# One inference pass of two transformer blocks: four dense projections of the second block made as seven block products each

## The edit

The groups `qnorm`, `conv` and `om` (16 groups, 4 chunks) leave `dense`. Their four chunks become seven block products each and share one helper with the four merge chunks: chunks 0 to 3 are products 0 to 27, the merge chunks 28 to 55. Chunk 0, the banded queries, is made before the banded attention; products 7 to 27 stand beside its steps. The token sums take the place of `x`, which is stored to memory after the norm and loaded again after the last product; so POOL makes them before the attention. Weight sums of chunks 0 to 3 are made by POOL too, one of them in place. The roots of the query norm, before a product with a matrix of ones and a reciprocal of 128x512 for each of four groups, are now made with tokens on partitions (16 columns for two groups), and PE spreads them back over the head features. The gate rows, the scans and the gate columns stand ahead of the attention instead of beside it. Two small inputs are loaded with a different semaphore.

```diff
         G2 += [("knorm", b + 1, 0), ("va2", b + 1, 0), ("va2", b + 1, 1)]
-        G2 += [("qnorm", b + 2, c) for c in range(4)]
-        BESIDE = len(G2)
-        G2 += [("conv", b + 3, c) for c in range(4)] + [("conv", b + 4, c) for c in range(4)]
-        G2 += [("om", b + 5, c) for c in range(4)]
...
         def beside(a):
-            n, steps = 2 * (len(G2) - BESIDE), len(PAIRS) + 3
-            return [(BESIDE + q // 2, q % 2) for q in range(n * a // steps, n * (a + 1) // steps)]
+            steps = len(PAIRS) + 3
+            return range(7 + 21 * a // steps, 7 + 21 * (a + 1) // steps)
...
+        def side_bank(n):
+            if n < 7:
+                return 4 + n % 4
+            return 4 + n % 2 if n < 28 else 5 if n < 42 else 4 + (n - 42) % 4
+
+        X_KEPT = [48 if i == 1 else 32 for i in range(NT)]
+        CONV_AFTER = {11: 0, 12: 1, 14: 2, 15: 3, 18: 4, 19: 5, 20: 6, 21: 7}
...
+            def side_h_sum(n, a, b):
+                pool.wait_ge(x_load[n], X_KEPT[n])
+                pool.tensor_tensor(side_h[n], a, b, ALU.subtract).then_inc(t_sums, 1)
                 pool.wait_ge(t_sums, 37 + n)
 
+            def side_w_sums(c):
+                wv = ring_view(C_SIDE + c, KT, 512)
                 a11, a12, a21, a22 = (wv[:, 4 * k:4 * k + 4, 256 * n:256 * n + 256] for n in range(2) for k in range(2))
+                s1_, s2_, s4_ = early_w + [a12] if c < 4 else gate_w[(c - 4) // 3]
+                pool.wait_ge(ring_load[(C_SIDE + c) % 2], 16 * ((C_SIDE + c) // 2 + 1))
+                if c not in (0, 4, 7):
+                    pool.wait_ge(side_prod, 7 * c - 1)
                 pool.tensor_tensor(s1_, a21, a22, ALU.add).then_inc(w_sums, 1)
                 pool.wait_ge(w_sums, 64 + 4 * c + 1)
                 pool.tensor_tensor(s2_, s1_, a11, ALU.subtract).then_inc(w_sums, 1)
                 pool.wait_ge(w_sums, 64 + 4 * c + 2)
+                if c < 4:
+                    pool.wait_ge(side_prod, 7 * c + 2)
                 pool.tensor_tensor(s4_, a12, s2_, ALU.subtract).then_inc(w_sums, 1)
+                pool.wait_ge(side_prod, 7 * c + 3)
                 pool.tensor_tensor(s1_, a11, a21, ALU.subtract).then_inc(w_sums, 1)
                 pool.wait_ge(w_sums, 64 + 4 * c + 4)
...
+            pool.wait_ge(turn_evac, turned_by(T_N1, NT - 1))
+            side_h_sum(0, b12, b11)
+            side_h_sum(1, b22, side_h[0])
+            side_h_sum(2, b22, b12)
+            side_h_sum(3, side_h[1], b21)
+            for c in range(4):
+                side_w_sums(c)
             pool.wait_ge(pv_done, N_UNITS1 + NT)
             pool.wait_ge(scan_done, 1)
+            for c in range(4, 7):
+                side_w_sums(c)
             pool.wait_ge(num_done, 8)
             pool.wait_ge(wexp_done, 56)
+            side_w_sums(7)
...
+            def side_product(n):
+                c, name = n // 7, PRODUCTS[n % 7]
+                bank = side_bank(n)
+                use_chunk(C_SIDE + c)
+                wv = ring_view(C_SIDE + c, KT, 512)
+                w_s = early_w + [wv[:, 4:8, 0:256]] if c < 4 else gate_w[(c - 4) // 3]
+                if name == "P1":
+                    lhs, rhs = wv[:, 0:4, 0:256], hT[:, 0:4, 0:256]
+                    group(bank, side_kept, 2 * c + 1)
+                elif name == "P5":
+                    lhs, rhs = w_s[0], side_h[0]
+                    pe.wait_ge(w_sums, 64 + 4 * c + 1)
+                    pe.wait_ge(t_sums, 37)
+                    group(bank, side_kept, 2 * c + 2)
+                else:
+                    if name == "P2":
+                        lhs, rhs = wv[:, 4:8, 0:256], hT[:, 4:8, 0:256]
+                    elif name == "P6":
+                        lhs, rhs = w_s[1], side_h[1]
+                        pe.wait_ge(w_sums, 64 + 4 * c + 2)
+                        pe.wait_ge(t_sums, 38)
+                    elif name == "P3":
+                        lhs, rhs = w_s[2], hT[:, 4:8, 256:512]
+                        pe.wait_ge(w_sums, 64 + 4 * c + 3)
+                    elif name == "P7":
+                        lhs, rhs = w_s[0], side_h[2]
+                        pe.wait_ge(w_sums, 64 + 4 * c + 4)
+                        pe.wait_ge(t_sums, 39)
+                    else:
+                        lhs, rhs = wv[:, 4:8, 256:512], side_h[3]
+                        pe.wait_ge(t_sums, 40)
+                    group(bank, side_read, 7 * c + SIDE_READ[name])
+                for j in range(2):
+                    for k in range(4):
+                        ins = pe.matmul(ps[:, bank, 256 * j:256 * j + 256], lhs[:, k, j * P:(j + 1) * P], rhs[:, k, :],
+                                        start=(j == 0 and k == 0), stop=(j == 1 and k == 3))
+                ins.then_inc(side_prod, 1)
...
+                    sp.wait_ge(turn_src, 4 * NORM[T_N1] + NT)
+                    for i in range(NT):
+                        sp.dma_start(x_dram[i * P:(i + 1) * P, :], x[:, i, :]).then_inc(x_load[i], 16)
...
+                    sp.wait_ge(side_read, 56)
+                    for i in range(NT):
+                        sp.wait_ge(x_load[i], X_KEPT[i])
+                        sp.dma_start(x[:, i, :], x_dram[i * P:(i + 1) * P, :]).then_inc(x_load[i], 16)
...
+            def pair_sums(pair, bank):
+                pe.wait_ge(sq_done, 2 * pair + 3)
+                group(bank, hstd_done, pair + 2)
+                for q in range(2):
+                    for i in range(NT):
+                        ins = pe.matmul(ps[:, bank, 8 * q + 2 * i:8 * q + 2 * i + 2],
+                                        stage[:, 0, 512 * q + i * P:512 * q + (i + 1) * P], ones[:, 0:P:64],
+                                        start=True, stop=True)
+                ins.then_inc(ssb_done, 1)
+
+            def spread_roots(pair, banks):
+                pe.wait_ge(pair_roots, pair + 1)
+                for q, bank in enumerate(banks):
+                    group(bank, qkn_done, 2 * pair + q + 2)
+                    for i in range(NT):
+                        for h in range(2):
+                            at = 16 * pair + 8 * q + 2 * i + h
+                            ins = pe.matmul(ps[64 * h:64 * h + 64, bank, i * P:(i + 1) * P],
+                                            hrs[:, at:at + 1].broadcast_to([P, 64]), ident[:, :], start=True, stop=True)
+                    ins.then_inc(roots_spread, 1)
+
+            side_product(0)
+            gate_rows_out()
+            for n in range(1, 6):
+                side_product(n)
+            pair_sums(0, 2)
+            side_product(6)
+            spread_roots(0, (7, 2))
+            gate_columns()
...
+                    for n in beside(a):
+                        side_product(n)
+                    if a == 0:
+                        pair_sums(1, 7)
+                    if a == 1:
+                        spread_roots(1, (6, 7))
...
+            def pair_recip(pair):
+                dve.wait_ge(hstd_done, pair + 2)
+                dve.reciprocal(hrs[:, 16 * pair:16 * pair + 16], hstd[:, 16 * pair:16 * pair + 16]).then_inc(pair_roots, 1)
+
+            def query_norm(c, bank):
+                dve.wait_ge(roots_spread, c + 1)
+                dve.scalar_tensor_tensor(out=qT[:, c, :], in0=qT[:, c, :], scalar=gqk[:, 0:1], in1=ps[:, bank, :],
+                                         op0=ALU.mult, op1=ALU.mult).then_inc(qkn_done, 1)
...
+            def side_post(n):
+                c, name = n // 7, PRODUCTS[n % 7]
+                first, fifth, acc_, both_ = side_tmp[c]
+                out_ = side_out[c]
+                bank = ps[:, side_bank(n), :]
+                at = 7 * c
+                if name in ("P1", "P5"):
+                    return
+                dve.wait_ge(side_prod, n + 1)
+                if name == "P2":
+                    dve.wait_ge(side_kept, 2 * c + 1)
+                    dve.tensor_tensor(out_[:, 0:2, 0:256], wide(first), wide(bank), ALU.add).then_inc(side_read, 1)
+                elif name == "P6":
+                    dve.wait_ge(side_kept, 2 * c + 2)
+                    if c:
+                        dve.wait_ge(side_read, at)
+                    dve.tensor_tensor(acc_, first, bank, ALU.add).then_inc(side_read, 1)
+                    dve.wait_ge(side_read, at + 2)
+                    dve.tensor_tensor(both_, acc_, fifth, ALU.add).then_inc(side_read, 1)
+                elif name == "P3":
+                    dve.wait_ge(side_read, at + 3)
+                    dve.tensor_tensor(out_[:, 0:2, 256:512], wide(both_), wide(bank), ALU.add).then_inc(side_read, 1)
+                elif name == "P7":
+                    dve.tensor_tensor(acc_, acc_, bank, ALU.add).then_inc(side_read, 1)
+                    dve.wait_ge(side_read, at + 5)
+                    dve.tensor_tensor(out_[:, 2:4, 256:512], wide(acc_), wide(fifth), ALU.add).then_inc(side_read, 1)
+                else:
```

(130 more changed lines are left out.)

329 lines of the change are left out of this document (81 added, 248 removed).

## The program it belongs to

```python
h = rmsnorm_2(x, norm1_g[l])
proj = h @ w_in[l]
qa, ka, va, qm, km, vm, om, gm, mg = split_cols(proj, IN_SPLITS)
ya = windowed_gqa(qa, ka, va, ...)      # q = rmsnorm_2(q per head of 64, q_gain) * 64 ** -0.5, a band of 3 x 128 keys
ym = mlstm_branch(qm, km, vm, om, gm, ...)   # a centred convolution of width 5 over qm and km, silu, scan, * sigmoid(om)
gates = jax.nn.sigmoid(mg + merge_b[l])
u = gates[..., :D_MODEL] * (ya @ w_branch_attn[l]) + gates[..., D_MODEL:] * (ym @ w_branch_mlstm[l])
x = x + u @ w_out[l]
x = x + hier_moe(rmsnorm_2(x, norm2_g[l]), ...)   # 32 experts, two per token
```

## Baseline

| what | value |
|---|---|
| time, median of 3 runs | 1690.46 us (1690.29 to 1691.58) |
| the profiled execution: its own time, and its span | 1692.13 us, 1690.3 us |
| PE busy, share of the span | 1632.5 us, 97% |
| DVE busy | 737.7 us, 44% |
| ACT busy | 387.9 us, 23% |
| POOL busy | 192.7 us, 11% |
| chain that ended last, by engine | PE 87%, DMA 8%, DVE 2%, SyncE's queue 1%, issue 1% |
| HBM read, written | 306.99 MB, 15.73 MB |

### Its profile

How to read it: one execution, slowest core, us unless ns; L and a number is a source line. 1 busy time by engine, 2 the same in 40 slices (tenths; PEclk the granted TensorE clock), 3 DMA queues, 4 the chain that set the end, 5 groups by cost and what they waited for, 6 DMA issues and landing times.

```text
span 1690.3 us, 18090 instructions
## 1 busy us (share of the span) xinstructions
PE 1632.5 (97%) x7006; PEld 947.7 (56%) x7006; DVE 737.7 (44%) x1526; ACT 387.9 (23%) x823; POOL 192.7 (11%) x206
## 2 busy tenths in 40 slices
PE   8999999999999999999999999999999999998986
PEld 4444454578888888875444678644533333333332
DVE  3387786455444634451676256334512121121111
ACT  4443663510000000021365224101411111110110
POOL 1000000000000000010000424114022222221211
PEclk9999999999999999999999999999999999999998
DMA  5531114030221222322111111736899999999995
GB/s 188 125 75 50 51 50 147 3 112 0 100 91 59 100 100 91 107 65 101 50 50 50 51 50 51 225 109 249 345 361 419 416 418 417 423 412 419 421 417 214
DMA packets 74850, 303.63 MB, mean 180 GB/s; under 512 B 13005, under 2 KB 14162, under 8 KB 62092
## 3 DMA queue, kind: packets, MB, share of 16 engines
q1 hardware_dynamic: 64144, 287.40, 43.3%
q0 software_dynamic: 9872, 12.91, 3.7%
q10 hardware_dynamic: 748, 2.15, 0.3%
HBM read 306.99 MB, written 15.73 MB: 191 GB/s over the span
## 4 chain that ended last, share of the span: by engine, by line
PE 87%; DMA 8%; DVE 2%; SPq 1%; issue 1%; ACT 0%; POOL 0%; POOLq 0%; DVEq 0%; ACTq 0%
PE ps L1203 11%; PE ps L1247 11%; PE ps L1652 10%; PE ps L1071 9%; PE ps L1344 7%; PE ps L1491 6%; PE ps L1669 5%; DMA W<-in_w_expert_up 5%; PE ps L1107 3%; PE ps L1067 3%; PE ps L1530 3%; PE ps L1556 3%; DMA yT<-in_w_expert_up 2%; PE ps L1355 2%; PE ps L1126 1%; SPq L764 1%
## 5 line engine op out<-in xcount | busy, mean ns | idle before, releaser
L3004 DVE SCALAR_TENSOR_TENSOR smb<-smb,ptb,ps 64x512 f32<-64x512 f32 x34 | 38.3, 1125 | 278.3 <-ACT smb L2126 278.3
L1071 PE MATMUL ps<-W 128*128 128x512 f32 (+1 forms) x336 | 149.3, 596 | 1.3 <-ACT W L1789 1.3
L1652 PE MATMUL ps<-W,cmask 128*64 128x512 f32 x480 | 132.2, 606 | 4.4 <-DMA W<-in_w_expert_up 2.1
L1652 PE MATMUL ps<-W,gb 128*64 128x512 f32 x480 | 131.1, 607 | 3.7 <-DMA W<-in_w_expert_up 3.7
L1344 PE MATMUL ps<-W 128*128 128x512 f32 x272 | 122.3, 599 | 1.9 <-DVE yT L2644 1.9
L1203 PE MATMUL ps<-yT,W 128*128 128x256 f32 x512 | 113.0, 379 | 0.0
L1669 PE MATMUL ps<-W,ptb 128*64 128x512 f32 x464 | 107.7, 606 | 2.2 <-DVE ptb L3010 2.2
L1247 PE MATMUL ps<-W,mix 128*128 128x256 f32 x496 | 108.5, 379 | 0.0
L1203 PEld LDWEIGHTS ps<-yT,W 128*128 128x128 f32 x512 | 97.4, 190 | 13.1
L1071 PEld LDWEIGHTS ps<-W 128*128 128x128 f32 (+1 forms) x336 | 61.2, 188 | 74.7 <-issue 72.9
L1247 PEld LDWEIGHTS ps<-W,mix 128*128 128x128 f32 x496 | 94.3, 190 | 12.7
(11 more groups left out here) (479 smaller groups left out, 2433.7 us busy)
## 6 DMA issues: line engine op xcount, KB each, us to landing
W<-in_w_expert_up SPq DMA_DIRECT2D x26, 2048.0 KB, 31.8
W<-in_w_expert_down SPq DMA_DIRECT2D x24, 2048.0 KB, 33.3
W<-in_w_expert_gate SPq DMA_DIRECT2D x23, 2048.0 KB, 30.9
W<-in_w_in SPq DMA_DIRECT2D x16, 2048.0 KB, 7.8
W<-in_w_up SPq DMA_DIRECT2D x8, 2048.0 KB, 8.1
W<-in_w_down SPq DMA_DIRECT2D x8, 2048.0 KB, 7.7
W<-in_w_out SPq DMA_DIRECT2D x4, 2048.0 KB, 7.8
yT<-in_w_expert_down SPq DMA_DIRECT2D x4, 2048.0 KB, 35.0
```

Of the source, the lines that this page charges most:

```text
L1071: ins = pe.matmul(ps[0:n, bank, :], wv[:, k, j * P:j * P + n], hT[:, k, :], start=(k == 0), stop=(k == KT - 1))
L1652: ins = pe.matmul(ps[64 * part:64 * part + 64, 2, :], xsT[s][:, k, :], w[part][:, k, :], start=(k == 0), stop=(k == KT - 1))
```

## A guess before measuring

PE was taken to bound the attention, DMA the experts. Terms -15.3 - 4.2 + 7.5 + 3 + 6 + 1.5 + 3 - 2 gave -0.5 us; the forecast was 1689.5 us, 8 times in 10 between 1684 and 1697.

## Timing with the edit

Change in run time: +1.1%.

The changed kernel takes 1708.88 us (median of 4 runs, 1708.41 to 1709.25), the kernel before 1690.45 us beside it: a ratio of 1.011, with a 95% interval from 1.0098 to 1.0121, so 18.4 us slower. The profiled execution of the changed kernel took 1708.70 us and spans 1706.9 us, 16.6 us more than the span before; the traces can explain those 16.6 us.

What follows compares the result with a forecast made beforehand.

Steps and rivals of the forecast that it cites:

- the term for the attention: Beside the attention: DVE over nine tenths full where the convolutions lie, so PE should wait about 3 us there.
- The way to the other side: Attention: DVE, slowed beside POOL's sums, paces the steps; PE waits 10 us rather than 3, giving 1697 us.
- The saving by block products: PE: 16 dense groups of 115.1 us replaced by 224 block matmuls of 99.8 us, saving 15.3 us.
- the roots' matmuls: Added on PE: 7.5 us for spreading the roots, and perhaps 3 us for 16 narrow sums of squares.
- the products with ones: Four products with ones leave PE in the query norm, saving 4.2 us.
- The spreading: Spreading the roots on PE: 32 matmuls of 128 columns, 64 records at about 0.12 us, adding 7.5 us.
- The narrow sums: Added on PE: 16 narrow sums of squares, perhaps 3 us.
- the 9 us forecast for the whole: PE's work over the whole kernel falls by about 9 us.
- 6 us of wait for the gate rows: Ahead of the attention: rows some 14 us behind the first value group, PE's other work about 9 us; 6 us wait.
- 1.5 us for the roots: Roots for the first steps of the attention add perhaps 1.5 us.
- x to memory and back: Storing and reloading x, 2 MB each way, falls where DMA is not full and costs nothing.
- What is saved ahead moves the end by as much: Experts' DMA stream, full at 418 GB/s, starts when earlier work is done, so savings ahead move the end equally.

## Afterwards

### Why the prediction was wrong

The prediction was 1689.5 us, between 1684 and 1697 us, with slower by over 0.2% held the least likely. (Its own sum, -0.5 us from the 1690.46 us of before, gives 1690.0 us.) The measured time is 1708.9 us.

**The main cause.** POOL (GpSimd) makes the weight sums of three of the four chunks beside the banded attention, in 12 sums of 128x1024 of about 2.4 us, ten of them in the attention itself and two just ahead of it. Where such a sum overlaps a DVE operation with two SBUF inputs, or the softmax scaling from SBUF to SBUF, the DVE operation stands until the sum is over: a convolution operation of 0.75 us took 2.7 us. DVE was busy 100.1 us in the 138.8 us of the attention instead of 82.3 us in 126.5 us, PE waited 15.9 us there instead of 3.0 us, and its granted clock fell to a mean of 0.94. With those 12 sums cut to eight columns, and nothing else changed in the program (its results are then other numbers), the attention took 118.1 us: 20.7 us less than with them, and 8.4 us less than before the change. Of the 20.7 us, 12.3 us were waits, and 8.4 us were the same matmuls at a lower clock (PE busy 122.9 us with the sums, 114.5 us without them). Put the other way round, 12 sums of that size whose results went unused, beside the attention of the old kernel cost it 8.0 us (ratio 1.0048, interval 1.0031 to 1.0064).

This is as the Trainium skill has it ("SBUF — State Buffer", section "Who interferes with whom"): GpSimd has no SBUF ports of its own but shares DVE's second pair, a DVE instruction with two SBUF inputs contends with a GpSimd instruction that reads SBUF, one with at most one SBUF input outside the modes that use both ports does not, and the one that comes second is blocked altogether. The trace agrees in both halves: the operations that stood (convolution steps, the sum of two columns, the softmax scaling) have two SBUF inputs or, the scaling, go from SBUF to SBUF over 256 or 384 columns, while the combining operations that read one input from PSUM and began in a sum took 0.69 us, against 0.68 us elsewhere; the combining of the same size with both inputs in SBUF took 2.31 us at 818.07 us, in a sum, and 0.69 us outside of one, and an operation on a single SBUF column, at 845.44 us in the middle of a sum, kept its 0.21 us. The same section of the Trainium skill lists the scaling's instruction (tensor_scalar) among those that can enter a mode with both ports; the trace names no mode, but 128 more columns cost the scaling 67 ns (350 and 417 ns) where they cost an operation that reads PSUM 135 ns (416 and 551 ns). That it is the shared ports which hold DVE up is the Trainium skill's explanation; the runs show which operations stand and for how long.

**The step that failed** is the term for the attention: "DVE is over nine tenths full where the convolutions lie, and PE should wait about 3 us there". It was worked out from DVE's durations in the old trace, where POOL was idle beside the attention, and POOL's sums were left out of it as if they were free. They took 17.4 us of DVE's time, on an engine that by the same count had less than a tenth to spare. The rest of that term was right: with the sums cut, DVE was busy 9.3 of the 10 us from 855 us on, where convolutions lie, PE was busy in all 10, and in the whole attention PE stood idle 3.6 us. The way to the other side that the prediction named was this very one, DVE slowed beside POOL's sums, but it was priced at 10 us of waits and a time of 1697 us. Against the 3 us expected, the gaps alone came to 15.9 us, and the clock was not in the sum at all: it cost the 8.4 us more. After a wait of 4.9 us a product took 5.63 us instead of 3.65 us. The profile shows a mean between the two levels of 2.4 and 1.2 GHz; the Trainium skill ("TensorE: Matmul & The Clock Gate", section "What's actually happening") has it that idleness brings the lower one, which fits the order of these rows.

**PE's work.** The saving by block products was put at 15.3 us, and the roots' matmuls at 7.5 + 3 us against 4.2 us for the products with ones. The spreading took 3.9 us of PE, not 7.5 us: its price was taken from a matmul with 128 weight columns, and here two matmuls with 64 each, for the two heads, write different halves of the partitions, and seem to run side by side (no run isolates this). The records of the attention's value matmuls, which do the same, start in pairs at the same moment in the trace, 895.08 us and 895.08 us for instance. The narrow sums took 3.7 us. Over the attention without POOL's sums PE was busy 114.5 us instead of 123.5 us, so the 9 us forecast for the whole were there in that stretch alone, both at the full clock. The saving was real; the sums took more than it away.

**Ahead of the attention.** Forecast were 6 us of wait for the gate rows and 1.5 us for the roots. Measured were 2.1 us and 1.6 us, and 1.9 us in a place that the prediction did not see: the first product goes to the PSUM bank that the banded keys still hold. So the waits on this path, 4.0 us, were less than the 6 us, since the chain to the gate rows was shorter than the 14 us assumed. In the changed kernel it ran like this, from the reciprocal through two scalings, a copy of the keys, and two table loads to the turning of the rows:

```profile
786.46 3.36 DVE stage L2610
789.84 0.74 DVE W L2613
790.60 0.77 DVE W L2613
...
792.04 0.63 ACT W L1976
...
793.21 1.28 ACT L1969
...
794.75 1.28 ACT L1970
...
797.31 1.39 PE ps L1318 x8
```

From the end of the first group of the banded values, 784.84 us, to the rows it is 12.5 us, of which PE's other work fills 8.5 us, near the 9 us of the prediction. When the rows were turned two products later, with the first product in another bank, the gaps fell by 1.9 us and the stretch from the banded values to the first score was 42.2 us, against 42.6 us in a run that was the same but for that: 2.1 us of the wait had moved to DVE's next result, and the clock was lower behind it. This stretch grew by 2.6 to 4.2 us over the 40.0 us of before, and it is not what made the kernel slow.

**x to memory and back** was said to cost nothing. It put 2 MB ahead of the second half of the branch weights in one queue: those landed 21.3 us after issue instead of 15.1 us, and PE waited 2.4 us. With x loaded behind them that wait was gone, but the kernel took 1707.7 us (1704.9 to 1709.6), within the spread of the others. So the step was wrong about the queue, and nearly right about the end. The stretch from the output projection to the end was 552.1 us in the changed kernel and 554.6 us before, and PE waited 16.7 us there for expert weights instead of 19.4 us. Why is open: that the stream was further ahead because the work before it took longer does not fit, since the kernel before with 12 POOL sums came to the projection 8.7 us late and still took 553.8 us, and the changed kernel with its sums cut came only 2.5 us late and took 551.6 us (though its experts may have had other tokens).

**What is saved ahead moves the end by as much**: this held to about 2.5 us, also with the sign turned, since the 19.1 us lost up to the output projection came out as 16.6 us at the end. In the kernel before with 12 POOL sums, 8.7 us lost there came out as 7.9 us of the span.

### What to carry to other kernels

Before work is given to an idle POOL, look at what DVE does in the same microseconds: each POOL operation on SBUF that meets DVE operations with two SBUF inputs (or a scaling from SBUF to SBUF) is to be counted as DVE time too, here 1.2 to 1.7 us of a 2.4 us sum in the mean, and 2 us where an operation comes just behind the sum's start. Where DVE has less room than that, the sums belong in another stretch, or DVE's operations beside them should read PSUM; neither was run here. And a wait of PE that is some microseconds long is not the whole price, since the matmuls behind it can run at a lower clock: here 12.3 us of waits brought 8.4 us more.

### What the runs showed that was not expected

- The length of the DVE operation doesn't matter, only how much of the POOL sum is left when it comes. A sum of 128x2 elements, 0.15 us by itself, took 2.3 us where it fell into a POOL sum, and PE waited 3.3 us behind it in one place (the turning of the probabilities at 938 us). In all, the sum of two columns rose from 156 to 385 ns in the mean in the changed kernel. Nor are two inputs needed: with the gate rows turned later, a copy of 128x16 elements from SBUF to SBUF, otherwise 0.17 us, began in a sum at 796.79 us and took 2.22 us.
- POOL pays too, but little: its sums went from 2.35 us alone to as much as 2.69 us beside DVE, while the DVE operations went from 0.75 to 2.74 us.
- The POOL sums of the first chunk, which run ahead of the attention, hit DVE too: a scan took 3.2 us instead of 1.2 us there and a sum of 36x512 elements 2.8 us instead of 0.7 us. PE did not wait behind these two.
- The same stretch of the same program differs between runs by its clock. Ahead of the attention the same two waits of 1.9 and 2.1 us went with a mean granted clock of 0.96 in the changed kernel and of 1.00 in the run with x loaded back later, which is the same program up to there: PE was busy 40.2 us in the one and 38.6 us in the other. The merge stage took 133.5 us at a mean granted clock of 1.00 and 136.4 us at 0.97, the latter with x loaded back later, which is a change behind that stage. Differences of 2 or 3 us between single traces are to be read with that in mind.
